# Attention probabilities turned before they are weighed: values stationary for four heads, paired scores, and three moved steps in an eight-core encoder layer

## Chip, cores and metric

One Trainium2 chip, all 8 NeuronCores, one program. Each core computes its own 64 frames of the prompt and the 32 frames before them; on core 0 the decode request stands in the place of those 32. Core 7's last rows give the new caches. No core talks to another. The metric is the device time in microseconds of the slowest core; lower is better. A core has five engines that run their own instruction lists and meet at semaphores: PE (matrix products), DVE (VectorE), ACT (ScalarE), POOL (GpSimd) and SP, which here only issues DMAs.

## The reference, cut to what matters

One encoder layer of width 1024: a half feed-forward step, a mixer, a second half feed-forward step, and a gated per-layer embedding. The change is in the mixer:

```python
z = rms_norm(r, norm_mix_pre) @ w_in              # q | k | v | b | c | xv
# head group A: 8 query heads, 2 kv heads, 64 wide
scores = einsum('bqkgd,bskd->bkgqs', qg, kk) * ATTN_SCALE
probs = sink_softmax(scores, sinks)               # e / (sum(e) + exp(sink - m))
out = einsum('bkgqs,bskd->bqkgd', probs, vv)
# head group B: b * causal_depthwise_conv3(c * xv)
mixed = concat([rms_norm(attn_out, norm_attn_out), rms_norm(conv_out, norm_conv_out)]) @ w_out
r = r + rms_norm(mixed, norm_mix_post)
```

Everything is float32. Large products are split: each weight chunk and each operand is written as a high part (fp32r) and a low remainder, and three products (high by high, low by high, high by low) are summed.

## The kernel before, in words

**Weights and the ring.** All weights are 84 chunks of 128 x 2048 floats (1 MB), loaded in order by SP (L286). Chunks 0 to 21 are the first half of the first feed-forward, 22 to 32 its second half, 33 keys and values, 34 and 35 queries, 36 and 37 the columns c, 38 and 39 xv, 40 and 41 b, 42 to 45 (`OUT`) the output projection, 46 to 78 (`FFN2`) the second feed-forward in 33 steps, 79 (`PROJ`) and 80 to 83 (`GATE`) the embedding. Chunk 79 is the last but four.

ACT writes the high part of a chunk (`split`, L347, or in halves `split_half`, L355) into `whi`, DVE the low part (L602, L612) into `wlo`; both have four places. PE then uses the chunk and counts `chunk_used`. A load may be issued when DVE has made the low part of the chunk that stood in its place (`lo_made`); a core's 16 DMA engines move it. There are six places, `raw`; from chunk 51 on three more join (`grown`). So chunk 49 waits for the low part of 43, chunk 50 for that of 44, 54 for that of 45, 55 for that of 46, and since SP's list is in order, 51 to 53 stand behind 50. Chunk 51 also waits for the last use of the mixer's columns, chunk 52 for the second `m_scaled`.

**Attention.** `scores(pair)` (L1053) makes the scores of two heads. A head's queries and keys lie in partitions 0 to 63 for kv group 0 and 64 to 127 for group 1; a pair holds two heads of one group. DVE scales and masks a pair and takes its maximum (`soften`), ACT exponentiates. Behind the columns b PE shifts the convolution's input by two matmuls of 512 columns (L1076), turns four heads' probabilities (three transposes a head, L910), and then alternates `weigh(h)` (three matmuls with 64 columns, probabilities stationary, L1096) with `turn_probs(h + 4)`. A turned head is copied out of PSUM by ACT (even heads, L489) or DVE (odd heads, L734). Four warm-up matmuls (`stay_warm`, L941) stand before the turning of the normalised convolution output (`turn_mixed(0)`).

**Order around it.** `MIXED` takes the convolution half first (i = 0, chunks 42 and 43), the attention half second (i = 1, chunks 44 and 45). Each half goes: product (L770 or L779) on DVE; square and root on ACT (L498, L500); reciprocal and scaling on DVE (`mixed`, L740, L742); turned on PE; high part on ACT (L505); low part on DVE (`mixed_low`, L750); then 24 matmuls of 512 columns. All lists are written out by hand, and every engine runs its own in order. After the projection ACT squares the two halves of the result (L513), DVE applies the gain (L792) and updates the residual `r` (L815); ACT also splits chunks 46 and 47 between, and DVE 46, 47.

**In the second feed-forward** ACT does, step by step, hidden high part (L554), SiLU (L566), and the split of the chunk four ahead; DVE the hidden low part (L861), the low part of the chunk three ahead and the product with SiLU (L878).

Of the kernel before, what the change touches and what calls it, by code (L numbers as in the profile page):

```python
# [29 lines left out]
F32 = mybir.dt.float32  # L30
F32R = mybir.dt.float32r
ALU = mybir.AluOpType
ACT = mybir.ActivationFunctionType
# [66 lines left out]
def encoder_layer(nc):  # L100
# [25 lines left out]
    with ctx:  # L126
# [6 lines left out]
        def places(*groups):  # L133
# [39 lines left out]
        (hs,), (s_sb, pT, c_sb, cin, t_a, t_b, m_nat), (hs2, grown1, grown2) = places(  # L173
            [("hs", [P, KF, 2, N1], F32R)],
            [("s_sb", [NB, NH, NK], F32), ("pT_turned", [P, NH, 3, NB], F32)]
            + [("c_sb", [NB, DA], F32), ("cin_sb", [NB + 2, DA], F32), ("t_a", [NB, DA], F32), ("t_b", [NB, DA], F32)] + [("m_nat", [NB, 2, DA], F32)],
# [41 lines left out]
        h2_lo_made, p_lo_made, h2_made, half_hi_made = (  # L218
            sem(n) for n in ("h2_lo_made", "p_lo_made", "h2_made", "half_hi_made"))
# [37 lines left out]
        TURN_BANKS = (0, 1, 6, 7)  # L257
        C_BANK, X_BANK, B_BANK, V_BANK = 2, 3, 5, 4
        SHIFT_BANKS = (C_BANK, X_BANK)
        PV_BANK = V_BANK  # L260
# [4 lines left out]
        with nc.Block() as block:  # L265
# [72 lines left out]
            def _(act):  # L338
# [143 lines left out]
                split(OUT + 1)  # L482


                for h in range(0, NH, 2):
                    if h == 4:
                        split(OUT + 2)
                    act.wait_ge(p_turned, h + 1)
                    nc.scalar.activation(pT[:, h], bank[:, TURN_BANKS[h % 4], 0:3 * NB].rearrange("p (n q) -> p n q", n=3),  # L489
                                         ACT.Copy).then_inc(p_act, 1)  # L490
                    if h == 4:
                        split(OUT + 3)
# [3 lines left out]
                for i, (n, b) in enumerate(MIXED):  # L496
                    act.wait_ge(conv_made if n else attn_made, 1)
# [3 lines left out]
                                         scale=1.0 / DA).then_inc(m_rooted, 1)  # L501
                    for k in range(4):
# [93 lines left out]
            def _(dve):  # L596
# [8 lines left out]
                def split_half(c, half):  # L605

                    at = slice(half * (W // 2), (half + 1) * (W // 2))
                    if not half and c == GATE + 1:
                        dve.wait_ge(half_hi_made, 2)
                    else:  # L610
                        dve.wait_ge(hi_made, c + 1)
# [119 lines left out]
                def odd_head(h):  # L731

                    dve.wait_ge(p_turned, h + 1)
                    nc.vector.tensor_copy(pT[:, h], bank[:, TURN_BANKS[h % 4], 0:3 * NB].rearrange("p (n q) -> p n q", n=3)).then_inc(p_dve, 1)  # L734
# [9 lines left out]
                def mixed_low(i):  # L744

                    n, b = MIXED[i]
                    for k in range(4):
# [19 lines left out]
                odd_head(5)  # L767
# [10 lines left out]
                dve.wait_ge(pv_done, 1)  # L778
                nc.vector.tensor_tensor(m_nat[:, 0].rearrange("p (h d) -> p h d", h=NH),  # L779
                                        bank[0:NB, PV_BANK].rearrange("p (h d) -> p h d", h=NH),  # L780
                                        rden[:].unsqueeze(2).broadcast_to([NB, NH, DH]), ALU.mult).then_inc(attn_made, 1)
# [126 lines left out]
            def _(pe):  # L908
# [140 lines left out]
                def scores(pair):  # L1049
                    for n in range(2):  # L1050
                        g, j = divmod(2 * pair + n, 4)
                        part = slice(g * DH, (g + 1) * DH)
                        mm = nc.tensor.matmul(bank[0:NB, SCORE_BANKS[pair] + n, 0:NK], qT[part, j], kall[part, :], start=True, stop=True)  # L1053
                    mm.then_inc(scored, 1)
# [18 lines left out]
                pe.wait_ge(cin_made, 1)  # L1073
                pe.wait_ge(conv_cache_in, 16)
                for n, b in enumerate(SHIFT_BANKS):
# [257 lines left out]
```

## Time and profile before

| | us |
|---|---|
| median of two runs | 357.03 (356.46 and 357.60) |
| the profiled execution, its own time | 357.73 |
| its span, slowest core (5) | 355.9 |
| spans of all cores | 353.3 to 355.9 |
| DVE busy, of core 5's span | 288.4 (81%) |
| ACT busy | 244.0 (69%) |
| PE busy | 338.5 (95%) |

The span runs from the first to the last instruction of a core; the execution's own time is 1.83 us longer. Matmuls overlap in the records, so a busy PE is not a PE at its peak. Times in the rows are from the start of the core's span; core 5 unless a row's group says another.

### The profile page before, as it was taken

To read this page: it belongs to the slowest core of one execution; us is meant where nothing else is said; L and a number is where in the kernel's file an instruction comes from. 1 tells how busy PE (TensorE), PEld (TensorE's weight loads), DVE (VectorE), ACT (ScalarE), POOL (GpSimd) and SP (SyncE) were. 2 spreads that over 40 slices of the span, in tenths; PEclk is the share of its full clock that TensorE was granted. 3 is DMA by queue.
4 is the path that set the end of the run, shared out by engine and by line. 5 is a ranking of instruction groups with operands and counts; after the bars stand their busy time and mean duration, and the time that the engine had idled before them with its cause. 6 is when DMAs were issued, how large, how long until landed. Compare 5 with 4: busy or idle time off the path is not lost.

```text
span 355.9 us, 5058 instructions; the slowest of 8 cores (353.3 to 355.9 us)
## 1 busy us (share of the span) xinstructions
PE 338.5 (95%) x1994; PEld 288.1 (81%) x1994; DVE 288.4 (81%) x328; ACT 244.0 (69%) x324; POOL 53.1 (15%) x69
## 2 busy tenths in 40 slices
PE   8698999999999999999999999999999999998991
PEld 8698999999999999998886668765777777775671
DVE  1578999999999774553999998788999888888784
ACT  4776867666666755544589784759877777777874
POOL 0332223222222122422500000000000000000000
PEclk9999999999999999999999998999999999999997
DMA  6999999977667678576039996999999999999001
GB/s 119 353 322 327 340 324 335 334 238 233 234 231 231 222 275 269 203 251 222 2 118 278 318 352 187 292 322 321 335 333 336 351 337 336 344 335 347 31 2 44
DMA packets 15052, 92.41 MB, mean 260 GB/s; under 512 B 1904, under 2 KB 3250, under 8 KB 4308
## 3 DMA queue, kind: packets, MB, share of 16 engines
q1 hardware_dynamic: 14800, 90.70, 76.9%
q10 hardware_dynamic: 228, 1.38, 1.5%
q8 instruction: 16, 0.26, 0.3%
q14 instruction: 8, 0.07, 0.1%
HBM read 91.16 MB, written 0.92 MB: 259 GB/s over the span
## 4 chain that ended last, share of the span: by engine, by line
PE 78%; DVE 7%; ACT 6%; DMA 5%; issue 2%; SPq 1%; DVEq 0%; ACTq 0%
PE bank L948 14%; PE bank L933 11%; PE bank L934 11%; PE bank L935 11%; PE bank L952 9%; PE bank L998 9%; PE bank L1002 5%; DMA raw<-w 5%; DVE wlo L602 3%; ACT whi L347 3%; PE bank L910 2%; PE bank L1096 2%; PE bank L927 1%; PE bank L1053 1%; PE bank L921 1%
## 5 line engine op out<-in xcount | busy, mean ns | idle before, releaser
L602 DVE TENSOR_TENSOR wlo<-raw,whi 128x2048 fp32r<-128x2048 f32 x68 | 163.4, 2408 | 6.7 <-ACT whi L347 6.3
L347 ACT ACTIVATE whi<-raw 128x2048 fp32r<-128x2048 f32 x69 | 131.6, 1911 | 21.6 <-PE bank L1002 10.4
L948 PE MATMUL bank<-xs,whi 128*128 128x384 f32 x352 | 65.8, 339 | 4.1 <-ACT whi L386 2.4
L948 PEld LDWEIGHTS bank<-xs,whi 128*128 128x128 f32 x352 | 60.0, 188 | 4.9 <-ACT whi L386 2.8
L933 PE MATMUL bank<-whi,xs 128*96 128x512 f32 (+1 forms) x160 | 62.5, 391 | 0.9 <-DVE xs L822 0.6
L935 PE MATMUL bank<-wlo,xs 128*96 128x512 f32 (+1 forms) x160 | 61.2, 382 | 0.0
L934 PE MATMUL bank<-whi,xs 128*96 128x512 f32 (+1 forms) x160 | 61.0, 381 | 0.0
L952 PE MATMUL bank<-xs,wlo 128*128 128x192 f32 x352 | 42.7, 273 | 0.2 <-DVE wlo L602 0.2
L952 PEld LDWEIGHTS bank<-xs,wlo 128*128 128x128 f32 x352 | 42.4, 191 | 0.5 <-DVE wlo L602 0.5
L933 PEld LDWEIGHTS bank<-whi,xs 128*96 128x96 f32 x160 | 25.9, 162 | 11.6 <-DVE wlo L602 1.5
L998 PE MATMUL bank<-hs,whi 128*128 128x384 f32 x176 | 34.5, 341 | 0.0
L935 PEld LDWEIGHTS bank<-wlo,xs 128*96 128x96 f32 x160 | 25.9, 162 | 9.7
L934 PEld LDWEIGHTS bank<-whi,xs 128*96 128x96 f32 x160 | 25.9, 162 | 8.2
L998 PEld LDWEIGHTS bank<-hs,whi 128*128 128x128 f32 x176 | 30.1, 189 | 0.4 <-DVE hs L640 0.4
L602 DVE TENSOR_TENSOR wlo<-grown,whi 128x2048 fp32r<-128x2048 f32 x12 | 27.4, 2286 | 0.4 <-ACT whi L347 0.3
L397 ACT ACTIVATE half_b<-bank 128x384 f32<-128x384 f32 x22 | 10.7, 485 | 22.4 <-PE bank L952 22.4
L319 POOL TENSOR_TENSOR gate<-gate,rstd 128x192 f32<-128x192 f32 x22 | 15.1, 686 | 71.5 <-DVE gate L645 65.4
L347 ACT ACTIVATE whi<-grown 128x2048 fp32r<-128x2048 f32 x12 | 22.9, 1912 | 4.2 <-PE bank L935 4.2
L1002 PE MATMUL bank<-hs,wlo 128*128 128x192 f32 x176 | 22.2, 272 | 0.0
L1002 PEld LDWEIGHTS bank<-hs,wlo 128*128 128x128 f32 x176 | 22.2, 191 | 0.0
L663 DVE TENSOR_TENSOR yT<-bank,half_b 128x192 f32<-128x192 f32 x8 | 2.9, 358 | 20.5 <-ACT half_b L419 20.5
L327 POOL TENSOR_TENSOR sq<-sq 128x192 f32<-128x192 f32 x6 | 13.1, 2180 | 32.6 <-ACT sq L421 32.6
(148 smaller groups left out, 413.4 us busy)
## 6 DMA issues: line engine op xcount, KB each, us to landing
raw<-w SPq DMA_DIRECT2D x71, 1024.0 KB, 11.5
grown<-w SPq DMA_DIRECT2D x12, 1024.0 KB, 14.0
g_nat_sb<-g_nat ACTq DMA_DIRECT2D x1, 1152.0 KB, 9.2
raw<-w SPq DMA_DIRECT2D x2, 512.0 KB, 8.7
xT_sb<-xT SPq DMA_DIRECT2D x2, 384.0 KB, 7.1
conv_w_sb<-conv_w SPq DMA_DIRECT2D x1, 576.0 KB
cin<-cin_sb ACTq DMA_DIRECT2D x1, 192.0 KB, 6.6
y<-r SPq DMA_DIRECT2D x1, 192.0 KB, 2.1
```

The source lines that it names most:

```text
L319: nc.gpsimd.tensor_tensor(gate1[:, f % 2], gate1[:, f % 2], rstd[:, 1], ALU.mult).then_inc(gate_scaled, 1)
L327: nc.gpsimd.tensor_tensor(sq[:, 0], sq[:, 0], sq[:, m], ALU.add).then_inc(y_folded, 1)
L347: nc.scalar.activation(whi[:, c % SPLIT], raw_of(c), ACT.Copy).then_inc(hi_made, 1)
L397: nc.scalar.activation(half_b[:, f % 2], bank[:, f % 2 * 2:f % 2 * 2 + 2, N1:2 * N1], ACT.Copy)\
L602: nc.vector.tensor_tensor(wlo[:, c % SPLIT], raw_of(c), whi[:, c % SPLIT].bitcast(F32), ALU.subtract).then_inc(lo_made, 1)
L933: nc.tensor.matmul(dst, x_hi, hi(c, at, n), start=start, stop=False)
L934: nc.tensor.matmul(dst, x_lo, hi(c, at, n), start=False, stop=False)
L935: return nc.tensor.matmul(dst, x_hi, lo(c, at, n), start=False, stop=stop)
L948: nc.tensor.matmul(bank[:, f % 2 * 2 + part, 0:2 * N1], hi(f, (part * KD + k) * P, P), xs[:, k].rearrange("p a t -> p (a t)"), start=(k == ...
L952: return nc.tensor.matmul(bank[:, f % 2 * 2 + part, 0:N1], lo(f, (part * KD + k) * P, P), xs[:, k, 0], start=False, stop=(k == KD - 1))
L998: nc.tensor.matmul(bank[:, 4 + m % 2, 0:2 * N1], hi(c, at + i * P, P), hs[:, k + i].rearrange("p a t -> p (a t)"), start=(k + i == 0), sto ...
L1002: mm = nc.tensor.matmul(bank[:, 4 + m % 2, 0:N1], lo(c, at + i * P, P), hs[:, k + i, 0], start=False, stop=(k + i == KF - 1))
```

## The change

1. `scores(pair)` takes one head of each kv group, so its two matmuls use different partitions. The order of heads changes with it (weights, gains and sinks are permuted on the host).
2. Heads are turned in the order 0, 2, 4, 6, 1, 3, 5, 7. The first four are turned before the shifts, the other four behind them. ACT copies five of the turned heads and DVE three.
3. `weigh(g)` takes four heads at once: the values of both groups are stationary (128 columns), the four heads' turned probabilities move (384 columns), three matmuls a group. The result is transposed, [head width, queries], so the useful half is copied out (`oT`: ACT for group 0, DVE for group 1), and PE turns it back with four transposes that stand behind the second operand step of the output projection.
4. `stay_warm(4)` goes. `turn_mixed(1)` moves two operand steps later in chunk 43.
5. ACT's splits of 43, 44, 45 and DVE's low parts of 43, 44, 45 move: DVE makes the low part of 43 in halves around `mixed(0)` (before: whole, ahead of the convolution's sums), that of 44 in halves around `mixed(1)` (before: around `mixed(0)`), and that of 45 whole behind `mixed_low(1)` (before: in halves around `mixed(1)`).

```diff
@@ scalar
-                split(OUT + 1)
-                for h in range(0, NH, 2):
-                    if h == 4:
-                        split(OUT + 2)
-                    act.wait_ge(p_turned, h + 1)
-                    nc.scalar.activation(pT[:, h], ...).then_inc(p_act, 1)
-                    if h == 4:
-                        split(OUT + 3)
+                for at in ACT_TURNS:          # (0, 2, 3, 5, 6)
+                    act.wait_ge(p_turned, at + 1)
+                    nc.scalar.activation(pT[:, TURN_ORDER[at]], ...).then_inc(p_act, 1)
+                    if at == 3:
+                        split(OUT + 1)
+                split_half(OUT + 2, 0)
...
                 for i, (n, b) in enumerate(MIXED):
+                    if i:
+                        split(OUT + 3)
...
+                    if i == 0:
+                        act.wait_ge(pv_done, 1)
+                        nc.scalar.activation(oT[0:DH], bank[0:DH, PV_BANKS[0], 0:4 * NB]..., ACT.Copy).then_inc(o_act, 1)
+                        split_half(OUT + 2, 1)
@@ vector
+                turned_copy(1)
                 dve.wait_ge(shifted, 1)
                 nc.vector.tensor_tensor(c_sb[:], ...)
                 dve.wait_ge(shifted, 2)
+                turned_copy(4)
                 nc.vector.tensor_tensor(t_a[:], ...)
-                odd_head(1)
-                odd_head(3)
-                split(OUT + 1)
...
-                odd_head(5)
+                turned_copy(7)
                 nc.vector.scalar_tensor_tensor(m_nat[:, 1], ...).then_inc(conv_made, 1)
-                odd_head(7)
-                split_half(OUT + 2, 0)
+                split_half(OUT + 1, 0)
                 mixed(0)
-                split_half(OUT + 2, 1)
+                split_half(OUT + 1, 1)
+                dve.wait_ge(pv_done, 2)
+                nc.vector.tensor_copy(oT[DH:P], bank[DH:P, PV_BANKS[1], 0:4 * NB]...).then_inc(o_dve, 1)
                 mixed_low(0)
                 dve.wait_ge(rden_made, 1)
-                dve.wait_ge(pv_done, 1)
+                dve.wait_ge(attn_turned, 1)
                 nc.vector.tensor_tensor(m_nat[:, 0]..., rden..., ALU.mult).then_inc(attn_made, 1)
-                split_half(OUT + 3, 0)
+                split_half(OUT + 2, 0)
                 mixed(1)
-                split_half(OUT + 3, 1)
+                split_half(OUT + 2, 1)
                 mixed_low(1)
+                split(OUT + 3)
                 split(FFN2)
@@ tensor
                 def scores(pair):
-                    for n in range(2):
-                        g, j = divmod(2 * pair + n, 4)
+                    for g in range(2):
                         part = slice(g * DH, (g + 1) * DH)
-                        mm = nc.tensor.matmul(bank[0:NB, SCORE_BANKS[pair] + n, 0:NK], qT[part, j], kall[part, :], ...)
+                        mm = nc.tensor.matmul(bank[0:NB, SCORE_BANKS[pair] + g, 0:NK], qT[part, pair], kall[part, :], ...)
...
+                for at in range(4):
+                    turn_probs(at)
+                pe.wait_ge(cin_made, 1)
+                pe.wait_ge(conv_cache_in, 16)
+                for n, b in enumerate(SHIFT_BANKS):
+                    nc.tensor.matmul(bank[0:NB, b], shift[:, n], cin[:], ...).then_inc(shifted, 1)
+                pe.wait_ge(p_act, 1)
+                turn_probs(4)
+                pe.wait_ge(p_dve, 1)
+                turn_probs(5)
+                pe.wait_ge(p_act, 2)
+                turn_probs(6)
+                pe.wait_ge(p_act, 3)
+                turn_probs(7)
                 pe.wait_ge(v_made, 1)
-                for h in range(NH):
-                    if h == NH - 1:
-                        stay_warm(4, C_BANK)
-                        turn_mixed(0)
-                    weigh(h)
-                    if h < 4:
-                        turn_probs(h + 4)
+                weigh(0)
+                pe.wait_ge(p_act, 5)
+                pe.wait_ge(p_dve, 3)
+                weigh(1)
+                turn_mixed(0)
...
-                            if (i, half, k) == (0, 1, 0):
+                            if (i, half, k) == (0, 0, 1):
+                                pe.wait_ge(o_act, 1)
+                                pe.wait_ge(o_dve, 1)
+                                for j in range(4):
+                                    tr = turn(bank[0:NB, ATTN_BANK, j * P:(j + 1) * P], oT[:, j], P)
+                                tr.then_inc(attn_turned, 1)
+                            if (i, half, k) == (0, 1, 2):
                                 turn_mixed(1)
```

## Rows read from the trace of the kernel before

**Rows 1.** The time line of PE, core 5: start us, us, what, [idle before it]

```profile
192.77 2.47 PE L1053 MATMUL bank<-kall,qT 64*96 64x320 f32 x12
...
200.93 1.31 PE L1053 MATMUL bank<-kall,qT 64*96 64x320 f32 x4
...
208.05 1.88 PE L1076 MATMUL bank<-cin_sb,shift_sb 98*96 98x512 f32 x4
209.77 1.16 PE L910 MATMUL bank<-ident_sb,s_sb 96*128 96x96 f32 x12
...
215.10 2.51 PE L1096 MATMUL bank<-v_sb,pT_turned 128*96 128x64 f32 x18
```

**Rows 2.** A stretch, core 5: busy PE, PEld, DVE, ACT, POOL, then clock

```profile
218.00:219.00 1.00, 1.00 (x7) 1.00 (x6) 1.00 (x2) 0.00 (x0) 0.00 (x0) 0.50 0.97 360
```

**Rows 3.** Core 6: its span, then the time lines of PE and DVE

```profile
core 6: 355.7 us, clock 0.994
...
209.46 1.88 PE L1076 MATMUL bank<-cin_sb,shift_sb 98*96 98x512 f32 x4
...
234.30 0.87 DVE L815 SCALAR_TENSOR_TENSOR r<-xn,stat,r 96x128 f32<-96x128 f32 x2
```

**Rows 4.** Groups on DVE, 208.6 to 234.3: count | busy us, mean ns | idle before

```profile
L602 DVE TENSOR_TENSOR wlo<-raw,whi 128x2048 fp32r<-128x2048 f32 x3 | 6.9, 2284 | 1.3 <-ACT whi L347 1.3
L612 DVE TENSOR_TENSOR wlo<-raw,whi 128x1024 fp32r<-128x1024 f32 x4 | 4.9, 1215 | 0.0
L750 DVE SCALAR_TENSOR_TENSOR xs<-bank,gT_sb,xs 128x96 fp32r<-128x96 f32 x8 | 2.0, 313 | 1.7 <-ACT xs L505 1.7
L734 DVE COPY pT_turned<-bank 128x288 f32<-128x288 f32 x4 | 1.7, 448 | 0.0
```

**Rows 5.** The time line of DVE, core 5

```profile
208.40 0.20 DVE L729 RECIPROCAL rden<-rden 96x8 f32<-96x8 f32 x1
...
209.97 0.69 DVE L758 TENSOR_TENSOR t_a<-bank,conv_w_sb 96x512 f32<-96x512 f32 x1 [0.17 <-PE bank L1076]
...
221.30 0.69 DVE L779 TENSOR_TENSOR m_nat<-bank,rden 96x512 f32<-96x512 f32 x1
...
223.31 0.48 DVE L742 TENSOR_SCALAR xn<-m_nat,stat 96x512 f32<-96x512 f32 x1
...
231.29 2.28 DVE L602 TENSOR_TENSOR wlo<-raw,whi 128x2048 fp32r<-128x2048 f32 x1
...
234.28 0.88 DVE L815 SCALAR_TENSOR_TENSOR r<-xn,stat,r 96x128 f32<-96x128 f32 x2
```

**Rows 6.** The time line of SP, core 5: issues of weight loads (0.33 us each)

```profile
208.31 5.66 SPq L286 DMA_DIRECT2D raw<-w  x2
...
219.22 0.33 SPq L286 DMA_DIRECT2D raw<-w  x1
```

**Rows 7.** Stretches, core 5: us, PE clock, DMA share, GB/s

```profile
214.00:216.00 2.00, 1.00 0.11 25
...
221.40:240.00 18.60, 1.00 0.99 304
...
280.00:320.00 40.00, 1.00 1.00 340
```

**Rows 8.** The load of chunk 79 alone, core 5, and its time to landing

```profile
L286 SPq DMA_DIRECT2D grown<-w x1: 328/328/328, 301.7 to 301.7; - x1
...
DMA to landing us min/median/max: 18.1/18.1/18.1
```

**Rows 9.** The chain that ended last, core 5: start us, us, what

```profile
321.73 0.23 PE bank L934
...
322.29 1.92 ACT whi L347
...
324.82 2.20 DVE wlo L602
327.02 0.40 DVE h L878
```

More of the change, by code:

```diff
@@ L501, in _ @@
                                          scale=1.0 / DA).then_inc(m_rooted, 1)
+                    if i == 0:
+                        act.wait_ge(pv_done, 1)
+                        nc.scalar.activation(oT[0:DH], bank[0:DH, PV_BANKS[0], 0:4 * NB].rearrange("p (j t) -> p j t", j=4), ACT.Copy)\
+                            .then_inc(o_act, 1)
+                        split_half(OUT + 2, 1)
                     for k in range(4):
@@ L608, in split_half @@
                     if not half and c == GATE + 1:
-                        dve.wait_ge(half_hi_made, 2)
+                        dve.wait_ge(half_hi_made, 3)
                     else:
@@ L729, in _, with turned_copy @@
                 nc.vector.reciprocal(rden[:], rden[:]).then_inc(rden_made, 1)
-                def odd_head(h):
-                    dve.wait_ge(p_turned, h + 1)
-                    nc.vector.tensor_copy(pT[:, h], bank[:, TURN_BANKS[h % 4], 0:3 * NB].rearrange("p (n q) -> p n q", n=3)).then_inc(p_dve, 1)
+                def turned_copy(at):
+                    dve.wait_ge(p_turned, at + 1)
+                    nc.vector.tensor_copy(pT[:, TURN_ORDER[at]],
+                                          bank[:, TURN_BANKS[at], 0:3 * NB].rearrange("p (n q) -> p n q", n=3)).then_inc(p_dve, 1)
                 def mixed(i):
@@ L1049, in scores @@
                 def scores(pair):
-                    for n in range(2):
-                        g, j = divmod(2 * pair + n, 4)
+                    for g in range(2):
                         part = slice(g * DH, (g + 1) * DH)
-                        mm = nc.tensor.matmul(bank[0:NB, SCORE_BANKS[pair] + n, 0:NK], qT[part, j], kall[part, :], start=True, stop=True)
+                        mm = nc.tensor.matmul(bank[0:NB, SCORE_BANKS[pair] + g, 0:NK], qT[part, pair], kall[part, :], start=True, stop=True)
                     mm.then_inc(scored, 1)
@@ L1071, in _, with turn_probs, weigh @@
                 columns(MIX + 7, B_BANK)
-                pe.wait_ge(cin_made, 1)
-                pe.wait_ge(conv_cache_in, 16)
-                for n, b in enumerate(SHIFT_BANKS):
-                    nc.tensor.matmul(bank[0:NB, b], shift[:, n], cin[:], start=True, stop=True).then_inc(shifted, 1)
                 KEYS = ((0, P), (P, CHUNK), (N1, WINDOW))
-                def turned(h):
-                    pe.wait_ge(p_dve if h % 2 else p_act, h // 2 + 1)
-                def turn_probs(h):
+                def turn_probs(at):
+                    h = TURN_ORDER[at]
                     pe.wait_ge(exp_made, h + 1)
-                    if h >= 4:
-                        turned(h - 4)
                     for n, (first, size) in enumerate(KEYS):
-                        tr = turn(bank[0:size, TURN_BANKS[h % 4], n * NB:(n + 1) * NB], s_sb[:, h, first:first + size], NB)
+                        tr = turn(bank[0:size, TURN_BANKS[at], n * NB:(n + 1) * NB], s_sb[:, h, first:first + size], NB)
                     tr.then_inc(p_turned, 1)
-                def weigh(h):
-                    g = h // 4
-                    turned(h)
+                def weigh(g):
+                    heads = pT[:].rearrange("p (j g) n q -> p g j n q", g=2)
                     for n, (_, size) in enumerate(KEYS):
-                        mm = nc.tensor.matmul(bank[0:NB, PV_BANK, h * DH:(h + 1) * DH], pT[0:size, h, n], v_sb[0:size, n, g * DH:(g + 1) * DH],
+                        mm = nc.tensor.matmul(bank[:, PV_BANKS[g], 0:4 * NB], v_sb[0:size, n], heads[0:size, g, :, n],
                                               start=(n == 0), stop=(n == 2))
-                    if h == NH - 1:
-                        mm.then_inc(pv_done, 1)
+                    mm.then_inc(pv_done, 1)
                 def turn_mixed(i):
@@ L1109, in _ @@
                 pe.wait_ge(scaled, 4)
-                for h in range(4):
-                    turn_probs(h)
-                pe.wait_ge(v_made, 1)
-                for h in range(NH):
-                    if h == NH - 1:
-                        stay_warm(4, C_BANK)
-                        turn_mixed(0)
-                    weigh(h)
-                    if h < 4:
-                        turn_probs(h + 4)
+                for at in range(4):
[3 more added lines that the diff above has]
+                for n, b in enumerate(SHIFT_BANKS):
+                    nc.tensor.matmul(bank[0:NB, b], shift[:, n], cin[:], start=True, stop=True).then_inc(shifted, 1)
+                pe.wait_ge(p_act, 1)
[6 more added lines that the diff above has]
+                turn_probs(7)
+                pe.wait_ge(v_made, 1)
+                weigh(0)
[3 more added lines that the diff above has]
+                turn_mixed(0)
                 for i, (n, _) in enumerate(MIXED):
```

25 lines of the change are left out of this document (16 added, 9 removed).

## The prediction

> **What bounds the kernel now.** I read the page first: PE looks full, DVE is at 81% and ACT at 69%, and the DMA engines are busy from two thirds of the span on. Such shares say little about one stage, so I then read, for the stretch from 190 to 240 us, the time line of each engine; then SP's issues with the DMA stretches; and last the chain that ended last, near its end.
>
> Three things are to be seen. First, between the end of the columns b and the first piece of the residual (the pair L1076, L815) a core takes 234.30 - 209.46 = 24.8 us [rows 3], and core 5 takes 234.28 - 208.05 = 26.2 [rows 1, 5]. The 1.4 us more are the TensorE clock: it was granted at 0.50, so 1.2 of 2.4 GHz, around 218 us on core 5 [rows 2], behind a long run of 64-column matmuls, while core 6 kept its clock. Second, DVE has almost no air in this stretch. Its idle time is 0.5 us ahead of the first shift product, 0.17 ahead of the second [rows 5], 1.7 at the low parts of operands and 1.3 at a chunk's low part [rows 4]. Its last piece is the low part of chunk 47 (231.29, issue to issue 2.20), a gain product, a reciprocal, and then `r` at 234.28 [rows 5]. Third, from 221.4 to the end of the weights the 16 DMA engines are never free: share 0.99 at 304 GB/s and 1.00 at 340, after a hole from 214 to 216 with share 0.11 [rows 7]. The hole is there because SP could issue no load between 213.64 and 219.22 [rows 6]: those two wait for the low parts of chunks 43 and 44.
>
> How full the DMA is matters at the end. Chunk 79 is issued at 301.7 and lands 18.1 later, at 319.8 [rows 8]. ACT begins its high part at 322.29, and that split is on the chain that ended last: ACT 1.92, then DVE's low part, then DVE's product `h` at 327.02 for which PE waits [rows 9]. So there is a margin of 322.3 - 319.8 = 2.5 us. It cannot grow on the way there, because PE takes a chunk in 12 matmuls of 0.23 [rows 9], 2.8 us, and the DMA brings one in 1.049 MB / 340 GB/s = 3.1 us [rows 7].
>
> **The change, part by part.**
>
> *Paired scores.* A product is two records, here called half-products. The shifts' four start 208.05 and the next work 209.77 [rows 1], so 0.43 each for 512 columns, and 0.27 for the 320 columns of the scores. The scores' twelve take 2.47 and four take 1.31 [rows 1], 0.21 and 0.33 each: in the twelve, which end with heads of the other kv group, some ran side by side; the four, of one group, did not. With a head of each group in every pair all should: half of 16 x 0.27 = 2.2, and two ends of 0.2, instead of 3.8. PE gains 1.1 us; the bounds are 0 and 1.9 (half of 3.8). On the end it is worth nothing: DVE has been busy without a hole to 208.6 [rows 5], and it makes the convolution's input and the last pair's maxima on the way.
>
> *Four turned heads ahead of the shifts.* Twelve transposes take 1.16 [rows 1]. PE is 1.1 early, so the shifts start at 208.1, where they started before. The cover is the paired scores; without them the convolution would be 1.1 later.
>
> *Convolution on DVE.* Behind the first shift product comes turned_copy(4), which needs a head turned behind the shifts (about 210.25), then `t_a` (210.6), two sums of 0.7, turned_copy(7) at 0.37 net of 0.448 [rows 4]. The product L770 starts near 213.0 and before at 215.2: low part 43 (2.2) is no longer ahead of it. From product to `m_scaled` the trace has, for the other half, 223.31 + 0.48 - 221.30 = 2.5 us, with half a low part hidden in it [rows 5]. So `m_scaled` is at 215.5.
>
> *Weighing.* 24 small products, 48 half-products of 0.13 (18 in 2.34 net [rows 1]), go: 6.3 us of PE, and with them the warm-ups (0.95 at full clock). In their place are 12 half-products of 384 columns. The trace has none of this shape: by columns 0.43 x 384/512 = 0.32 each, 3.8 us; as bounds 0.13 and 0.43 each, 1.6 and 5.2 [rows 1]. I take 3.8. Turns end at 211.0, the second group may start when DVE has copied its last head (213.2), so weighing ends at 215.1. At 5.2 it ends at 215.8; `m_scaled` (215.5) hides all but 0.3.
>
> *The way back.* The `oT` copy on DVE has 384 columns on 64 partitions. The nearest row has 288 [rows 4]: 0.45, so 0.55 (bounds 0.45 and 0.69). The four transposes back: 0.1 each by [rows 1] (12 in 1.16), at most 0.3.
>
> *Low part 43 and chunk 49.* DVE does half of it under the convolution's root and half behind `m_scaled`: 215.5 + 1.2 [rows 4] = 216.7. Before it was ready at 213.6 [rows 6]. SP's issue of chunk 49 waits, 3.1 later.
>
> *Low part 44 and chunk 50.* This is the term that decides. DVE: 216.7 + 0.5 for `oT` + 0.3 for the first operand low part [rows 4] = 217.5. PE: six matmuls of 0.23 [rows 9] = 1.4 and the four transposes 0.4, signal 0.2: 219.5. Then the product L779 and all up to `m_scaled`, 2.5: 222.0, and the second half of low part 44, 1.2: 223.2. Before it was ready at 219.2 [rows 6]: **4.0 us later**. The output projection starts 2 us earlier than on a core at full clock, but the attention half now hangs on its first two steps, while before it waited only for weighing. In SP's queue chunk 50 has 51, 52 and 53 behind it, which are otherwise free to go; all move with it. By the bounds of the copies, transposes and signals the shift is 3.0 to 5.0.
>
> *The residual.* `turn_mixed(1)` goes out at 222.8, the first low part follows 1.4 later, four take 0.9: DVE is free at 224.9. Then three low parts (45, 46, 47) at 2.2, two gain products at 0.6 and reciprocal with stat 0.3: 233.0. A core at full clock had 208.05 + 24.8 = 232.9. DVE has the same amount of work on both ways, so the compute side gains **nothing** on cores that kept their clock, and 1.3 us on core 5, if its clock stays up.
>
> *The end.* Before, the DMA engines ran without a pause from 221.4 and lost 214 to 216 and some of 220 to 221.4. After, chunk 50 and all that follow it start 4.0 later. No later issue makes this up: the engines are already full, and at the end a load waits 18.1 us between issue and landing, of which its own transfer is 3.1. Chunk 79 lands at 319.8 + 4.0 = 323.8. ACT needed it at 322.3. The chain behind ACT's split is 355.9 - 322.3 = 33.6 us long and stays: **span 357.4, +1.5**. What the compute side gained on core 5 disappears in front of this wait. Against the execution's own time this is 357.73 + 1.5 = 359.2; that execution was 0.7 over the median, so the median becomes 357.03 + 1.5 = 358.5.
>
> **The rule weighed.** The trace shows the engines full at 340 GB/s [rows 7], with all cores loading. The Trainium skill, page "HBM Reference", section "Specifications (TRN2)", gives an effective 358 GB/s for each of two cores on one domain. By that a chunk could come in an estimated 2.9 us, and 30 chunks would recover more than the whole shift. My sum takes the measured pace: from 221.4 to 319.8 chunks 50 to 79 come in, 30 in 98.4 us or 3.28 each [rows 7, 8].
>
> **Rivals.**
>
> *A: the transfers catch up (not slower).* The place is the DMA from 225 to 320, the price is my whole +1.5, and it decides if all 30 chunks come at the 340 GB/s of the late stretch and none at the 304 of the early one [rows 7]: 30 x 3.08 = 92.4 us instead of 98.4, a recovery of up to 6.0, where 1.5 is enough. For it: the slow beginning could come from all cores starting together with few loads queued. Against it: it would begin the same way after. Then the compute side stands: core 6's 355.7 [rows 3] remains, span -0.2, median 356.8. The page named above would make room for this.
>
> *B: DVE is not the bound (faster).* If the operand and low part times fall better than in my list, `r` comes with PE's projection, which ends some 2 us earlier; that needs ring margin as well, so shift below 3.0. Price: up to 1.5 off: median 355.5. Against it: 6.6 us of low parts stand in a row in front of `r`.
>
> *C: the clock.* PE now has about 1.5 us of waiting ahead of the projection and no warm-ups. If the clock is at 1.2 GHz there on a core with little margin, the two first steps and the transposes take 1.8 longer, and low part 44 with them: shift 5.8, median 360.3. For it: one core of eight had that clock in this place before [rows 2]. Against it: that was behind 64-column matmuls, which are gone.
>
> **How the numbers follow.** My forecast (+0.5 to +2.5 by the bounds 3.0 and 5.0 of the shift less the margin 2.5; 357.5 to 359.5) gets 0.52, A 0.23, B 0.13, C 0.12. The range takes in A and most of C: 356.2 to 360.3. A change of 2%, 7 us, is about what a measurement of this kernel can tell from none, and no case reaches it: faster 0.01, same 0.97, slower 0.02.
>
> **What would show it.** SP's issues: chunk 49 near 216.7, chunk 50 near 223.2, with DMA holes before both. L1053: 16 half-products in about 2.6 us in all. L1096: 12 half-products of 0.32. `r` (L815's successor) near 233. In the end ACT should wait for a weight load ahead of chunk 79's high part, and the chain that ended last should run through the DMA there. The prediction is wrong if chunk 50 is issued before 222, if the later chunks need under 3.1 us each, or if ACT never waits for a load behind 300.

## The result and the profile after

| | kernel before | changed kernel |
|---|---|---|
| time, median | 357.11 us (42 executions) | 358.55 us (43 executions, 357.13 to 360.93) |
| ratio, 95% interval | | 1.0034, 1.0023 to 1.0045 |
| profiled execution | 357.73 us, slowest core 355.9 | 359.66 us, slowest core 357.8 |

The medians differ by 1.4 us. The ratio, 0.34% or 1.2 us, is less than the 2% that make a verdict, but its interval lies clear of 1. The predicted 358.5 us was hit. Half of the reason given for it was not, as the experiments show. (A ratio compares the executions in which both dies ran alike, while a median counts all; this holds for everything below.)

The cores of the profiled execution, us from first to last instruction and mean granted clock:

```profile
core 0: 353.5 us, clock 0.989
core 1: 356.2 us, clock 0.989
core 2: 353.3 us, clock 0.997
core 3: 356.5 us, clock 0.992
core 4: 357.8 us, clock 0.990
core 5: 353.6 us, clock 0.989
core 6: 352.9 us, clock 0.997
core 7: 357.4 us, clock 0.980
```

These should not be averaged. Four cores (0, 2, 5, 6, with 352.9 to 353.6) are as fast as the fast ones before; the other four take 356.2 to 357.8. All through this part times are given *behind rden*, from the start of DVE's sum of the softmax denominators (L727 before, L736 after). That start comes between 206.6 and 209.4 us on every core of both profiles, so the change has no part in what lies ahead of it. It does spread the spans: core 6 before, which kept its clock, had 355.7 us because its start came at 209.4. A *fall* is a stretch in which the granted clock goes from 1.0 to 0.5. The two kernels, from DVE's and SP's time lines and the loads' landings:

| us behind rden | before, cores 0 to 4, 6, 7 | before, core 5 | after, cores 0, 2, 5, 6 | after, 1 and 7 | after, 3 and 4 |
|---|---|---|---|---|---|
| convolution product | 7.1 to 7.2 | 7.0 | 4.9 to 5.0 | 4.7, 4.9 | 4.9, 4.7 |
| chunk 49 issued | 5.5 to 5.7 | 5.4 | 8.6 to 8.7 | 8.4, 8.6 | 8.6, 8.4 |
| chunk 50 issued | 11.0 to 11.2 | 11.0 | 15.5 | 15.2, 15.5 | 16.8, 16.7 |
| residual starts | 24.9 | 26.1 | 24.9 to 25.0 | 24.7, 24.9 | 26.3, 26.3 |
| chunk 79 lands | 107.9 to 111.3 | 111.6 | 109.9 to 111.4 | 112.8, 113.0 | 114.5, 116.4 |
| ACT begins chunk 79 | 112.9 to 113.0 | 114.1 | 113.0 | 114.3, 114.5 | 114.5, 116.4 |
| end | 146.3 to 146.6 | 147.7 | 146.3 to 146.4 | 147.8, 148.0 | 148.0, 149.8 |
| clock falls to 0.5 at | | 217.6 | | 235.8, 237.0 | 217.7, 217.8 |

The slowest core is 4. First TensorE's time line there, which answers to [rows 1] (start us, us, what, [idle before it]):

```profile
192.64 1.86 PE L1064 MATMUL bank<-kall,qT 64*96 64x320 f32 x12
...
200.19 0.78 PE L1064 MATMUL bank<-kall,qT 64*96 64x320 f32 x4
...
206.78 1.15 PE L921 MATMUL bank<-ident_sb,s_sb 96*128 96x96 f32 x12
207.77 1.88 PE L1115 MATMUL bank<-cin_sb,shift_sb 98*96 98x512 f32 x4
209.49 1.16 PE L921 MATMUL bank<-ident_sb,s_sb 96*128 96x96 f32 x12
210.48 5.10 PE L1097 MATMUL bank<-pT_turned,v_sb 128*128 128x384 f32 x12
215.42 0.51 PE L921 MATMUL bank<-ident_sb,xn 96*128 96x96 f32 x4
...
219.97 1.06 PE L921 MATMUL bank<-ident_sb,oT 128*96 128x128 f32 x4
```

The scores are 1.1 us shorter and twelve turned transposes stand ahead of the shifts. Behind the turned convolution half (215.42) there is a wait of 1.6 us, and then the output projection begins. Stretches of the same core (busy PE, PEld, DVE, ACT, POOL, then clock, DMA share, GB/s), as [rows 2] had them:

```profile
215.00:217.00 2.00, 0.93 (x6) 0.37 (x4) 1.97 (x3) 2.00 (x6) 0.00 (x0) 1.00 0.04 14
217.00:218.00 1.00, 0.45 (x2) 0.41 (x3) 0.97 (x5) 1.00 (x1) 0.00 (x0) 0.91 0.00 0
218.00:219.00 1.00, 1.00 (x4) 0.68 (x3) 0.08 (x1) 0.65 (x1) 0.00 (x0) 0.50 0.56 90
219.00:221.00 2.00, 2.00 (x8) 1.48 (x7) 0.00 (x0) 0.00 (x0) 0.00 (x0) 0.50 0.88 348
221.00:224.00 3.00, 3.00 (x15) 2.04 (x14) 2.83 (x5) 1.02 (x3) 0.00 (x0) 0.96 0.23 93
```

The clock falls to 1.2 of 2.4 GHz just as the projection starts, and DVE, which needs four transposes that stand behind its first two steps, does nothing. The DMA engines, too, run empty twice: nearly from 215 to 218, and in part from 221 to 224 (share 0.23). DVE's and SP's time lines, as [rows 5, 6]:

```profile
217.09 0.99 DVE L760 SCALAR_TENSOR_TENSOR xs<-bank,gT_sb,xs 128x96 fp32r<-128x96 f32 x4
221.14 0.69 DVE L789 TENSOR_TENSOR m_nat<-bank,rden 96x512 f32<-96x512 f32 x1 [3.06 <-PE bank L921]
221.74 1.21 DVE L621 TENSOR_TENSOR wlo<-raw,whi 128x1024 fp32r<-128x1024 f32 x1
...
223.54 1.22 DVE L621 TENSOR_TENSOR wlo<-raw,whi 128x1024 fp32r<-128x1024 f32 x1
...
226.36 4.48 DVE L611 TENSOR_TENSOR wlo<-raw,whi 128x2048 fp32r<-128x2048 f32 x2
...
234.40 0.88 DVE L826 SCALAR_TENSOR_TENSOR r<-xn,stat,r 96x128 f32<-96x128 f32 x2
```

```profile
208.16 16.94 SPq L290 DMA_DIRECT2D raw<-w  x3
225.15 2.83 SPq L290 DMA_DIRECT2D grown<-w  x3
```

The halves at 221.74 and 223.54 are low part 44; behind them SP issues chunk 50 (the third of the first row) and at once 51 to 53. The chain that ended last shows the consequence, 100 us later:

```profile
299.62 2.21 DVE wlo L611
301.83 0.02 issue
301.84 22.60 DMA grown<-w
324.45 0.02 issue
324.47 0.84 ACT whi L351
```

Where the chain of before came from TensorE to ACT's split of chunk 79 [rows 9], that of core 4 comes from the load: issued at 301.84, landed 22.6 us later ([rows 8]: 18.1). But that is one core (core 3 waits too, by a hair). Cores 1 and 7 have 1.5 us of margin at chunk 79 and are long because their clock fell at 236. Ahead of that stands a second wait: TensorE has done its nine products of ones (eighteen records) and needs the residual for the next transposes. Core 0, before and then after:

```profile
230.02 2.17 PE L941 MATMUL bank<-ones 128*128 128x128 f32 x18
232.32 0.30 PE L910 MATMUL bank<-ident_sb,r 96*128 96x96 f32 x1
...
229.28 2.17 PE L952 MATMUL bank<-ones 128*128 128x128 f32 x18
232.56 0.30 PE L921 MATMUL bank<-ident_sb,r 96*128 96x96 f32 x1 [1.12 <-DVE r L826]
```

Before, this idle time is 0.1 us (232.19 to 232.32), after it is 1.1; two more, of 0.2 and 0.3 us, follow in both kernels.

### The profile page after: what moved, and what is told of

The parts are those of the page before. It is cut to its first block, busy times and chain, and to the rows that moved or that the text cites. A ratio compares the mean times of both kernels' runs of the same rounds, so it can differ in the third digit from the quotient of the medians.

```text
span 357.8 us, 4984 instructions; the slowest of 8 cores (352.9 to 357.8 us)
## 1 busy us (share of the span) xinstructions
PE 336.1 (94%) x1954; PEld 282.6 (79%) x1954; DVE 288.3 (81%) x328; ACT 244.6 (68%) x327; POOL 53.2 (15%) x69
## 4 chain that ended last, share of the span: by engine, by line
PE 66%; DVE 13%; DMA 10%; ACT 6%; issue 3%; POOL 1%; SPq 1%; DVEq 0%; ACTq 0%
PE bank L959 15%; PE bank L963 9%; PE bank L1009 9%; PE bank L944 7%; PE bank L945 7%; PE bank L946 7%; DMA grown<-w 6%; DVE wlo L611 6%; PE bank L1013 5%; DMA raw<-w 3%; ACT whi L351 3%; PE bank L921 2%; DVE wlo L621 1%; PE bank L938 1%; DVE xn L803 1%
## 5 line engine op out<-in xcount | busy, mean ns | idle before, releaser
L351 ACT ACTIVATE whi<-raw 128x2048 fp32r<-128x2048 f32 x68 | 129.8, 1912 | 21.7 <-PE bank L1013 10.4
L944 PEld LDWEIGHTS bank<-whi,xs 128*96 128x96 f32 x160 | 26.1, 163 | 14.1 <-issue 3.3
L946 PEld LDWEIGHTS bank<-wlo,xs 128*96 128x96 f32 x160 | 26.1, 163 | 9.9
L945 PEld LDWEIGHTS bank<-whi,xs 128*96 128x96 f32 x160 | 26.1, 163 | 8.1
L323 POOL TENSOR_TENSOR gate<-gate,rstd 128x192 f32<-128x192 f32 x22 | 15.2, 689 | 71.3 <-DVE gate L654 65.2
L944 PE MATMUL bank<-whi,hs 128*96 128x512 f32 x44 | 17.4, 395 | 1.9 <-DVE hs L872 1.9
```

What stands on the lines that cost most here:

```text
L323: nc.gpsimd.tensor_tensor(gate1[:, f % 2], gate1[:, f % 2], rstd[:, 1], ALU.mult).then_inc(gate_scaled, 1)
L351: nc.scalar.activation(whi[:, c % SPLIT], raw_of(c), ACT.Copy).then_inc(hi_made, 1)
L944: nc.tensor.matmul(dst, x_hi, hi(c, at, n), start=start, stop=False)
L945: nc.tensor.matmul(dst, x_lo, hi(c, at, n), start=False, stop=False)
L946: return nc.tensor.matmul(dst, x_hi, lo(c, at, n), start=False, stop=stop)
```

## The experiments

Two theories stood against each other. *Lag* (theory 1): low parts 43 and 44 are later, so the loads from 49 and 50 on are, and the slowest core waits at chunk 79. *Clock* (theory 2): TensorE has two waits that it did not have, or had shorter, one behind the turned convolution half and one ahead of the residual's turns, and its clock falls behind them.

| kernel | median us | ratio to before, 95% | median of core spans | core spans over 356 us |
|---|---|---|---|---|
| before, measured three times | 357.23, 358.03, 357.13 | | 354.2 in each | 33 of 592 |
| the change | 358.55 | 1.0034, 1.0023 to 1.0045 | 355.0 | 82 of 352 |
| the change again | 359.19 | 1.0060, 1.0038 to 1.0082 | 354.7 | 11 of 48 |
| half a low part in DVE's wait | 357.43 | 0.9991, 0.9969 to 1.0013 | 353.9 | 1 of 80 |
| both waits of TensorE filled | 357.25 | 1.0003, 0.9977 to 1.0030 | 354.1 | 3 of 96 |
| both edits | 356.02 | 0.9962, 0.9939 to 0.9984 | 353.5 | 0 of 80 |
| both edits, ten products | 356.28 | 0.9974, 0.9952 to 0.9996 | 353.6 | 0 of 96 |
| before, low parts later | 357.99 | 1.0011, 0.9988 to 1.0035 | 354.4 | 10 of 96 |
| the change, lighter loads | 358.29 | 1.0021, 1.0004 to 1.0039 | 355.0 | 14 of 88 |
| the change, first wait filled | 358.29 | 1.0016, 1.0000 to 1.0033 | 355.0 | 16 of 96 |
| the change, second wait filled | 359.62 | 1.0069, 1.0043 to 1.0095 | 354.6 | 12 of 48 |
| before, 13 products | 358.03 | 1.0000, 0.9981 to 1.0019 | 354.7 | 3 of 56 |
| before, no products | 358.87 | 1.0051, 1.0031 to 1.0071 | 356.0 | 23 of 48 |

The last two columns count every core's span in the compared executions. The time is that of the slowest of eight, so a mishap that meets one core in five decides most executions.

The kernels were measured in three groups, each beside the kernel before: half a low part, both waits filled, both edits with thirteen products, and low parts later in the first, on another chip than the rest; lighter loads, first wait filled and 13 products in the second; the others in the third. The change itself ran again in the third alone, so a ratio of the first or second group is set against a change that was measured at another time.

### Half a low part in DVE's wait

```
                 mixed_low(0)
+                split_half(OUT + 2, 0)
                 dve.wait_ge(rden_made, 1)
                 dve.wait_ge(attn_turned, 1)
...
-                split_half(OUT + 2, 0)
+                split_half(OUT + 2, 1)
                 mixed(1)
-                split_half(OUT + 2, 1)
+                split_half(OUT + 3, 0)
                 mixed_low(1)
-                split(OUT + 3)
+                split_half(OUT + 3, 1)
                 split(FFN2)
```

> The changed kernel, with the low part of chunk 44 taken earlier: its first half stands in VectorE's wait for the turned attention output (1.6 us on core 0, 3.1 on core 4), its second half right behind the attention product; the halves of chunk 45 fill the places that become free. Theory 1 (the weight stream's lag alone slows the change): low part 44 is ready at 13.7 us behind rden instead of 15.5 (before: 11.2), so about 2 of the 4.3 us come back, the last chunk lands some 2 us earlier, no core waits for it, and the ratio to the kernel before is 1.000 +- 0.0015 where the change has 1.0034. Theory 2 (the clock alone): the granted clock falls on as many cores and the ratio stays at 1.003. Rival 3 (VectorE's own chain to the residual is what counts): the residual starts 0.2 to 0.8 us earlier behind rden than 24.9 and the span goes with it, with or without the loads.

Measured: 0.9991. Chunk 50 is issued 13.4 to 13.7 us behind rden, and the residual starts at 24.0 to 24.4 instead of 25.0. So the edit did two things at once. Chunk 79 lands at 108.2 to 112.2, and no core waited for it, though one had 0.1 us of margin; the ends, 145.7 to 146.0 behind rden, lie some 0.5 us ahead of the change's fast cores, and that much is the residual's (rival 3). No clock fell in this one profile. The run shows that the loss can be won back by DVE's order, not yet what caused it.

### TensorE's two waits filled

```
                 weigh(1)
                 turn_mixed(0)
+                stay_warm(6, C_BANK)
...
-                stay_warm(9, 0)
+                stay_warm(13, 0)
```

> The changed kernel with TensorE kept busy in its two waits: six more 128x128 products of ones behind the turned convolution half (about 1.45 us, the wait there is 1.6), and thirteen instead of nine ahead of the residual's turns. Theory 2 (clock): the falls to 0.5 at 217.7 on cores 3 and 4 and at 236 to 237 on cores 1 and 7 go, every core ends at 146.3 us behind rden, and the ratio to the kernel before is 0.999 to 1.001. Theory 1 (lag of the weight stream alone): nothing on VectorE moves, chunk 50 is still issued 15.5 us behind rden, and the ratio stays at 1.003. If the falls come as often as in the change in spite of the products, the clock does not depend on this wait.

Measured: 1.0003, with chunk 50 at 15.5 and the residual at 24.9 as in the change. All eight cores kept their clock from 16 to 348 us. Three of them waited for chunk 79, and one of these for 1.4 us (its end: 147.7). So the lag is real here: it cost one core of eight 1.3 us, and it cost the ratio little as long as no clock fell.

### Both edits

> Both edits together: half of low part 44 in VectorE's wait, and the products of ones in TensorE's two waits. If lag and clock add up (1.2 us of the 1.4 or so at the median), this one is at or under the kernel before: ratio 0.997 to 1.000. If only the lag counts it equals the first kernel of this call, if only the clock counts the second.

Measured: 0.9962, a little better than the 0.997 to 1.000 expected, and faster than before by 0.4%; no core over 356 us. The two gains add: 1.0034 less 0.0043 and less 0.0031 would be 0.9960.

### The kernel before, with its low parts in the change's order

```
                 odd_head(3)
-                split(OUT + 1)
...
-                split_half(OUT + 2, 0)
+                split_half(OUT + 1, 0)
                 mixed(0)
-                split_half(OUT + 2, 1)
+                split_half(OUT + 1, 1)
...
-                split_half(OUT + 3, 0)
+                split_half(OUT + 2, 0)
                 mixed(1)
-                split_half(OUT + 3, 1)
+                split_half(OUT + 2, 1)
                 mixed_low(1)
+                split(OUT + 3)
                 split(FFN2)
```

> The kernel before, with nothing of the change but the order of VectorE's low parts: chunk 43 in halves around the scaled convolution half, chunk 44 in halves around the scaled attention half, chunk 45 whole behind it. TensorE's stream and its warm-ups stay as they were. Chunk 49 should be issued 8.3 us behind rden (before 5.6), chunk 50 at 15.3 to 15.5 (before 11.2), the residual at 24.9 to 25.1. Theory 1 (lag): the ratio is that of the change, 1.002 to 1.005, and the slowest core waits for chunk 79 or is within 1 us of it. Theory 2 (clock, which falls because TensorE waits without warm-ups): the ratio is 1.000 +- 0.001. Rival A of the prediction in its pure form (the transfers catch up): also 1.000, with the last chunk landing under 1 us later than before.

Measured: 1.0011, between the theories; its interval holds both 1.000 and most of the change's. Chunk 49 went out at 10.4 (expected 8.3; the change has 8.6, so this lag is not quite the change's), chunk 50 at 15.7, the residual started at 25.1. The trace is plainer than the ratio. On core 0 the chain runs through the load, as on core 4 of the change:

```profile
298.32 2.21 DVE wlo L602
300.53 0.02 issue
300.55 21.06 DMA grown<-w
321.61 0.02 issue
321.63 1.92 ACT whi L347
```

Four of eight cores waited for chunk 79 and ended at 146.7 to 147.6, the others at 146.5 to 146.6. The lag alone costs a core up to 1.1 us in this profile.

### The change, with lighter loads

```
+                    part = slice(0, W * 7 // 8 if 56 <= c < CHUNKS - 4 else W)
-                    sync.dma_start(raw_of(c), w_d[c])
+                    sync.dma_start(raw_of(c)[:, part], w_d[c][:, part])
```

> The changed kernel with seven eighths of each weight chunk from 56 on loaded (the last four chunks whole); the rest of each place keeps older weights, so the output is not the reference's. It takes some 9 us off the DMA engines ahead of chunk 79 and leaves issue times, VectorE and TensorE's stream up to the residual as in the change. Theory 1 (the weight stream's lag): no core waits for a load any more, the cores without a fall of the clock end at 146.3 us behind rden, the share of cores above 356 us (23% of all core spans in the change's runs, 4% in the runs of before) falls, and the ratio to before comes down from 1.0034 to about 1.001 to 1.002; what is left is the clock's. If the lag were all, it would be 1.000; if the clock were all (theory 2), 1.003.

The kernel leaves out an eighth of each of those loads, so its output is wrong; only its time is read. Measured: 1.0021, where 1.001 to 1.002 was expected. Chunk 79 was there 3.3 to 10.4 us before ACT wanted it on all eight cores, so no core waited for it, and the kernel was still slower than before. Five of eight clocks fell, three at 217 and two at 235 to 237. Those cores ended at 147.8 to 148.1 behind rden, the others at 146.2 to 146.5: a fall costs 1.5 us by itself. Core 3, stretches (busy PE, clock, DMA share, GB/s):

```profile
236.00:237.00 1.00, 1.00 (x6) 0.73 0.83 303
237.00:239.00 2.00, 2.00 (x6) 0.50 1.00 352
```

### Only one wait filled

> The changed kernel with the six products of ones in the first wait only (behind the turned convolution half, 1.6 us), the nine ahead of the residual's turns as they were. If the first wait is what the clock falls for, it does as well as the kernel with both waits filled (ratio 1.0003 there). If the second wait matters alone, it stays at 1.003. Between them: both count.

> The changed kernel with the second wait filled only: thirteen products of ones ahead of the residual's turns, none in the first wait. Theory 2 with both waits: falls near 217.7 as in the change (2 of 8 cores there, 3 of 8 in the kernel with lighter loads), none near 236; the ratio is between the change's 1.0034 and 1.0003 of the kernel with both filled, about 1.0015 to 1.0025. If it equals 1.0003, only the second wait counts.

Measured: 1.0016 and 1.0069. With the first wait filled three cores fell near 236 and none at 217; with the second filled four fell at 217 and none near 236. Core 0 of the first kernel:

```profile
217.00:219.00 2.00, 2.00 (x11) 1.00 0.79 299
234.00:235.00 1.00, 1.00 (x6) 0.89 0.96 287
235.00:236.00 1.00, 1.00 (x5) 0.50 0.88 229
```

Each wait has its own fall. The ratio of the second missed what I expected (1.0015 to 1.0025). In the same group the change itself gave 1.0060, so both stand high there, and six executions each do not rank them. Why the change stood 0.0026 higher in the third group than in the first measurement stays open.

### The kernel before, with more products and with none

```
-                stay_warm(9, 0)
+                stay_warm(13, 0)
```

> The kernel before with thirteen instead of nine products of ones ahead of the residual's turns. TensorE is 1.1 us idle there in before and in the change alike, so filling it should help both alike: if this is what the second kernel of the first call gained, the ratio is 0.997 to 0.999 here. If before loses nothing to this wait, 1.000; the four products more reach 0.1 to 0.3 us past the residual's first piece, which may cost as much.

```
-                        stay_warm(4, C_BANK)
```

> The kernel before without its four products of ones ahead of the turned convolution half (0.95 us of TensorE), so that TensorE waits there instead. Clock theory: falls to 0.5 near 217 to 219 on one to three of eight cores, where before had one in eight, and a ratio of 1.001 to 1.003. If TensorE's waits do not set the clock: 1.000, since VectorE's chain and the loads are those of before.

Measured: 1.0000 for thirteen products (the four more made ACT begin chunk 79 at 113.5 instead of 112.9 and gained nothing), and 1.0051 without the four. The first expectation rested on a misreading: the 1.1 us wait is the change's, while the kernel before has 0.1 us there, so there was hardly a wait to fill. The second was exceeded on both counts, with one to three falls and 1.001 to 1.003 expected. The clock fell on **all eight** cores, beginning between 217.8 and 220.8. Core 3:

```profile
218.00:219.00 1.00, 0.86 (x8) 1.00 0.25 94
219.00:220.00 1.00, 0.96 (x3) 0.61 1.06 131
220.00:221.00 1.00, 1.00 (x4) 0.50 0.44 180
```

TensorE waited 0.3 to 0.7 us more than with the products, no other line was touched, and chunks 49 and 50 went out at 5.6 and 11.2 as ever. This is the cleanest evidence of the clock's part: without products of ones worth 0.95 us of TensorE the kernel is 0.5% slower.

### Scores on the same half

```
                     for g in range(2):
-                        part = slice(g * DH, (g + 1) * DH)
+                        part = slice(0, DH)
```

> The changed kernel with both score products of a pair on the same half of TensorE's rows, as in before (group 0's heads computed twice, group 1's left out). The prediction gave the pairing 1.1 us of TensorE, hidden by VectorE: the 12 half-products should take 2.47 us instead of 1.86 and the 4 should take 1.31 instead of 0.78, while rden's start (207.1 to 209.4 us over the cores in before, 206.6 to 209.4 in the change) stays inside that spread and columns b end under 0.6 us later. If the pairing is worth something, rden starts 0.5 to 1.1 us later than its spread.

The kernel leaves out kv group 1's scores, so its output is wrong. One profiled execution: 360.91 us, cores 355.8 to 359.1. Core 0, TensorE:

```profile
192.43 3.47 PE L1064 MATMUL bank<-kall,qT 64*96 64x320 f32 x12
...
201.59 1.31 PE L1064 MATMUL bank<-kall,qT 64*96 64x320 f32 x4
...
208.71 1.15 PE L921 MATMUL bank<-ident_sb,s_sb 96*128 96x96 f32 x12
209.70 1.88 PE L1115 MATMUL bank<-cin_sb,shift_sb 98*96 98x512 f32 x4
```

rden starts where it did (207.4 to 208.5), but twelve half-products take 3.47 us, not the 2.47 I expected, because before, too, pairs of different groups met. The shifts start 1.9 us behind rden instead of 0.1 ahead of it, and the residual at 26.9 instead of 25.0. The 2.0 us that the shifts lost came back whole at the residual. By this the pairing's own 1.1 us is worth an estimated 1.1 us at the residual in the changed order; that was not measured alone.

### The change again, and the best version

> The changed kernel once more, unchanged, on the chip and in the rounds of this call, so that the others have it beside them: ratio 1.002 to 1.0045; spans above 356 us on 15 to 25% of the cores.

> The kernel with both edits of the first call (half of low part 44 in VectorE's wait, six products of ones behind the turned convolution half), but ten products of ones instead of thirteen ahead of the residual's turns: with thirteen TensorE was at them until about 0.4 us behind the moment when the residual's first piece stood ready. Both causes mended should again give about 0.996 of before, spans at 145.5 to 145.9 us behind rden, no core above 356 us. If the products' number matters for the clock, falls near 236 come back on some cores and the ratio is 0.998.

The repeat gave 1.0060, above the 1.002 to 1.0045 expected; 11 of 48 core spans over 356 us is the share expected. In its profile core 2 ended at 148.1 with its clock whole: it waited for chunk 79 and began it 1.7 us late. Its rden starts at 210.2, and so it was the slowest core of that execution, 358.3 us, without a fall. Core 7 ended at 149.4 with a fall at 217.4 and the wait. Ten products instead of thirteen kept every clock (0 of 8 fell) and gave 0.9974; with 0.9962 for thirteen the two can't be told apart. SP on core 0, chunk 50 now at 220.9, 13.7 behind rden:

```profile
207.35 13.91 SPq L290 DMA_DIRECT2D raw<-w  x3
221.31 1.61 SPq L290 DMA_DIRECT2D grown<-w  x3
```

### The falls counted

Over the profiles of before, the change and the twelve kernels, eight cores each. The first wait is TensorE's idle time around the turned convolution half; the second is the three idle times around the residual's first transposes together. A fall is counted when it begins in the wait or within 3 us behind it:

| first wait | falls at 217 to 221 | second wait | falls at 235 to 237 |
|---|---|---|---|
| 1.6 us (the change's order, not filled) | 13 of 48 | 1.6 us (not filled) | 8 of 40 |
| 0.3 us (filled) | 0 of 32 | 0.5 to 1.1 us (filled, shorter by the earlier residual, or the order of before) | 0 of 72 |
| 0.2 us (before, with its four products) | 1 of 24 | | |
| 0.5 to 0.9 us (before, without them) | 8 of 8 | | |

## Why the prediction held, and where it did not

*Paired scores.* Forecast 2.6 us for the sixteen half-products, measured 1.86 + 0.78 = 2.64 [rows 1 for before]. "On the end it is worth nothing" was true against before only in sum with the twelve transposes that stand ahead of the shifts, as the next step said; the run with the same half shows how thin the cover is. The Trainium skill, page "TensorE: Matmul & The Clock Gate", section "The mechanism", says that matmuls on different row groups of the array run at the same time; the 3.47 and 1.86 us agree.

*Shifts, convolution, `m_scaled`.* By core 5's rden (208.2) the forecast put the convolution product at 4.8, the residual at 24.8. Measured 4.9 and 25.0. The step "the compute side gains nothing on cores that kept their clock" held to 0.1 us, and core 5, whose clock stayed up this time, gained 1.1 us (26.1 to 24.9), which had been put at 1.3.

*Weighing.* Mis-sized: I took 0.32 us per half-product and 3.8 in all; measured 5.10 us, starts 0.42 apart, near the upper bound. It did no harm: `m_scaled` was at 214.7 on core 0, and the turned half started at 214.77.

*Chunks 49 and 50.* Forecast +3.1 and +4.0. Measured +3.0 and +4.3 on cores with a full clock, +5.6 on cores 3 and 4. The 0.3 too little lies in the attention product, at 11.8 behind rden for 11.3.

*The end: the step that failed.* "No later issue makes this up. Chunk 79 lands 4.0 later." On the cores that did not fall at 217 chunk 50 lands 3.9 later (20.9 for 17.0), but chunk 79 on the mean only 1.9 later (111.4 for 109.6). The 29 chunks between take 3.12 us each for 3.19: in the stretch that was full in both, core 0 now moves 340 GB/s from 240 to 280 us where it moved 330. ACT's wait for a load ahead of chunk 79, named as a sign, showed on two cores of eight, and on one of them by 0.3 us. Rival A was half right. I had taken the measured pace as a limit, and the engines still had something to give. The page "HBM Reference" of the Trainium skill, section "Specifications (TRN2)", has the 358 GB/s per core that I had set against my sum. No run here shows more than 347 from 240 to 280 or from 280 to 320 us, but the direction was the page's.

*Whose clock?* The second fault is in the frame: the sum was made on core 5, which before had the fallen clock and the small margin of 2.5 us, and I gave that core the lag. But a full-clock core has 1.6 to 5.1 us of margin, so after the change only some wait for a load. What makes the slowest core is mostly a fall *and* the lag, or a fall alone; in the repeat's profile it was the lag alone. Rival C named the first: a shift of 5.8, measured 5.6 on the two cores that fell at 217. I gave it 0.12 because the 64-column matmuls were gone; the run without the four products shows that these had been protecting before, and the change dropped them. C did not see the second wait at all, near 236, which decided cores 1 and 7.

How much is whose? Relief of the loads leaves 1.0021 of 1.0034, filled waits leave 1.0003, the lag alone in the kernel before gives 1.0011, all with intervals of 0.002 to 0.003 to each side and from groups in which the change did not run. The core spans point the same way: their median, 355.0 in the change and 354.7 in its repeat, is 355.0 with lighter loads and 354.1 with filled waits. The clock's part is then the larger, some 1 us of the 1.2 to 1.4, and the lag's the rest. That both exist is shown; the split between them is an estimate from overlapping intervals. So the number 358.5 came from the right schedule, a recovery that was missed, and a clock cost that was missed, of about the same size. That these two cancelled was luck.

On short waits the Trainium skill, page "TensorE: Matmul & The Clock Gate", section "A second HAM failure mode: psum-queue depth-cycling", tells of a bf16 kernel in which frequent brief idle spells between groups of matmuls make the clock swing between its two levels. The traces agree as far as they go: the falls stand behind waits of 0.5 to 1.6 us, here one or two of them and not a train.

## What to carry over

When a change moves or drops filler work, look at what each engine then waits for: TensorE's clock was held here by products of ones, and an edit that dropped four of them and opened a wait of 1.6 us seems to have lost more by it than by its schedule. Where an engine waits, put work there that frees something others need; half a low part did. With eight cores take margins from every core, not from the slowest one in one profile, and ask how often a mishap meets at least one of eight.

## What had not been expected of the hardware

- Half-products of 384 f32 columns on 128 rows start 0.42 us apart, as those of 512 do (0.43, [rows 1]). By columns it would be 0.32. The operand here is four heads picked with a stride; whether that is the cause was not tried.
- A wait of 0.5 to 0.9 us of TensorE in all, behind the run of 64-column matmuls, was followed by 1.2 GHz on eight of eight cores; 1.6 us behind the 384-column ones on 13 of 48.
- Two half-products of 320 columns on different halves of the rows cost together hardly more than one: twelve took 1.86 us, against 3.47 on the same half.
- A load stream whose engines read "full" (share 1.00) still made up 2 of 4 us of a late start: from 240 to 280 us core 0 moved 330 GB/s before and 340 after, both at a share of 0.99 to 1.00.
